# The rows of the first prompt group turned by DMA transposes instead of on TensorE, with the order of units and loads refitted

### What does this kernel compute?

```python
def _layer(x, mod, p, ctx_ckv=None, ctx_kr=None, rope=None):
    shift_a, scale_a, gate_a, shift_f, scale_f, gate_f = mod
    h = _rms(x, p['g_attn_pre']) * (1.0 + scale_a) + shift_a     # D_MODEL = 1024
    proj = h @ p['w_in']                                         # [cq 256 | ckv 128 | kr 32 | u 512 | v 512]
    ...
    u, v = jax.nn.gelu(proj[..., i2:i3]), jax.nn.gelu(proj[..., i3:])
    q = (_rms(cq, p['g_q']) @ p['w_uq']).reshape(B, T, MLA_HEADS, QK_NOPE + QK_ROPE)
    ckv = _rms(ckv, p['g_kv'])
    k, val = _expand_kv(ckv, kr, p['w_ukv'])      # latents: rotated, and the cached context ahead
    attn = _attend(q, k, val)                     # 8 heads
    sgu = _sgu(u, v, p['w_sgu'], p['b_sgu'], p['g_sgu'], p['beta_sgu'])
    mix = jnp.concatenate([attn, sgu], axis=-1) @ p['w_o']
    x = x + gate_a * _rms(mix, p['g_attn_post'])
    h = _rms(x, p['g_ffn_pre']) * (1.0 + scale_f) + shift_f
    f = jnp.square(jax.nn.relu(h @ p['w_ff1'])) @ p['w_ff2']
    x = x + gate_f * _rms(f, p['g_ffn_post'])
    return x, ckv, kr
```

### Which lines change?

- The P0 rows are turned by four DMA transposes on SyncE's queue, issued ahead of the broadcast of two gates; the eight `h.P0` units become eight `ht.P0` units, scaling in place on VectorE.
- The filling unit `fi.0`, two matmuls whose result nobody reads, is gone.
- The load of the P0 rows comes ahead of the modulation blocks 6, 4, 7 and 5; the weights of `v` and `u` come ahead of those too.
- Which engine copies the keys of a head out of PSUM is now named per head in ON_ACT (`Ke`, `Ko`). Before, VectorE copied the even and ScalarE the odd heads.
- WORK, ON_ACT and LOADS are otherwise reordered throughout.

```diff
 WORK = [
 ...
-    "park.4 V.S.6 vr.S vn.S.0 vn.S.1 pv.S.4.2 s.S.5.1 V.S.7 pv.S.5.0 vn.S.2 K.S.3.768 s.S.5.2 vn.S.3 m.4.0 sq.P0.0 park.5 pv.S.5.1 s.S.6.0 s.S.6.1 fi.0",
-    "V.S.8 sq.P0.1 sq.P0.2 pv.S.5.2 sq.P0.3 s.S.6.2 m.6.0 xr.P0 pv.S.6.0 s.S.6.3 m.5.0 sgu.S.0 sgu.S.1 pv.S.6.1 xn.P0.0 m.6.1 xn.P0.1 xn.P0.2 V.S.9 xn.P0.3",
-    "den.S.6 s.S.6.4 pv.S.6.2 pv.S.6.3 s.S.7.0 pv.S.6.4 s.S.7.1 h.P0.0 h.P0.1 h.P0.2 s.S.7.2 pv.S.7.0 pv.S.7.1 h.P0.3 h.P0.4 sgu.S.2 s.S.7.3 h.P0.5 m.7.0",
-    "h.P0.6 m.7.1 h.P0.7 s.S.7.4 pv.S.7.2 K.S.0.768 lat.P0.0 K.S.1.768 lat.P0.1 lat.P0.2 lat.P0.3 pv.S.7.3 s.S.0.3 pv.S.7.4 ms.P0 m.8.0 s.S.0.4 lr.P0",
+    "park.4 V.S.6 vr.S pv.S.4.2 vn.S.0 vn.S.1 s.S.5.1 vn.S.2 pv.S.5.0 K.S.3.768 V.S.7 vn.S.3 m.4.0 sq.P0.0 park.5 s.S.5.2 pv.S.5.1 s.S.6.0 V.S.8 s.S.6.1",
+    "m.6.0 pv.S.5.2 sq.P0.1 sq.P0.2 pv.S.6.0 sq.P0.3 s.S.6.2 s.S.6.3 xr.P0 sgu.S.0 m.5.0 pv.S.6.1 sgu.S.1 V.S.9 pv.S.6.2 xn.P0.0 xn.P0.1 m.6.1 xn.P0.2",
+    "xn.P0.3 den.S.6 m.7.0 pv.S.6.3 s.S.6.4 s.S.7.0 pv.S.6.4 ht.P0.0 s.S.7.1 pv.S.7.0 ht.P0.1 pv.S.7.1 ht.P0.2 ht.P0.3 ht.P0.4 ht.P0.5 s.S.7.2 s.S.7.3",
+    "m.7.1 ht.P0.6 ht.P0.7 pv.S.7.2 sgu.S.2 K.S.0.768 lat.P0.0 s.S.7.4 lat.P0.1 K.S.1.768 lat.P0.2 lat.P0.3 ms.P0 s.S.0.3 pv.S.7.3 m.8.0 pv.S.7.4 lr.P0",
 ...
 LOADS = [
-    "m.2 bs m.1 m.3 lat.0 lat.1 uqr c ctx x.O m.6 v ones m.4 u m.5 m.7 x.P0 m.10 m.8 m.9 m.11 o x.P1 r.S r.P0.0 w2.0 w1.1 w1.0 r.P0.1 w2.1 w1.3 w1.2 w2.3",
+    "m.2 bs m.1 m.3 lat.0 uqr lat.1 c ctx x.O v u ones x.P0 m.6 m.4 m.7 m.5 m.10 m.8 m.9 m.11 o x.P1 r.S r.P0.0 w1.0 w1.1 w2.1 r.P0.1 w2.0 w1.3 w2.2 w1.2",
 ...
+    def key_on_act(g, h, c0):
+
+        return on_act("%s.%s.%d.%d" % ("Ko" if h % 2 else "Ke", g, h // 2, c0))
+
 ...
         def latent(g, t):
-            if t == 0 and g == "P1":
+            if t == 0 and g == "P0":
+                assert ("u", "S", 3) in issued and ("lat", "S", 3) in issued
+            if t == 0 and g != "O":
                 pe.wait_ge(*h_dve.at((g, 7)))
-            if t == 0 and g != "P1":
+            if t == 0 and g == "O":
                 for kc in range(8):
                     pe.wait_ge(*turned_out("h.%s.%d" % (g, kc)).at(("h", g, kc)))
 ...
         def keys(g, p, c0):
             m, b = width(c0), bank("K.%s.%d.%d" % (g, p, c0))
+            own = [i for i in range(2) if not key_on_act(g, 2 * p + i, c0)]
+            if not own:
+                return
             dve.wait_ge(*b.full.at(("K", g, p, c0)))
             if g == "P0":
                 dve.wait_ge(*S[S_LAST % 2].full.at(("s", S_LAST)) if p == 3 else S[P0_V_LAST % 2].full.at(("s", P0_V_LAST)))
-            dve.tensor_copy(kT(g, 2 * p, c0, m)[0:64, :], b.ap[0:64, 0:m]).then_inc(b.out_dve.mark(("K", g, p, c0)))
+            for i in own:
+                last = dve.tensor_copy(kT(g, 2 * p + i, c0, m)[0:64, :], b.ap[64 * i:64 * i + 64, 0:m])
+            last.then_inc(b.out_dve.mark(("K", g, p, c0)))
 ...
         sp.dma_start(out=g_row[:, :], in_=g_rows).then_inc(g_row_in.mark("g", 16), 16)
+        turned_h("P0")
         for j in (4, 5):
             sp.wait_ge(*lat_dve.at(("O", "krb")))
             gate_spread_dma(j)
```

More of the change, by code:

```diff
@@ L62 @@
 WORK = [
[23 rows of a table removed]
[23 rows of a table added]
 ]
 ON_ACT = """
-V.P0.0 V.P0.2 V.P0.3 V.P1.1 V.P1.3 V.S.0 V.S.1 V.S.3 V.S.5 V.S.9 aT.P0.0 aT.P0.1 aT.P0.2 aT.P0.3 aT.P1.1 aT.P1.3 aT.S.1 aT.S.2 cT.P0.1 cT.P1.0 cT.P1.1
-cT.S.0 h.O.0 h.O.5 h.O.6 h.P0.3 h.P0.6 lat.O.0 lat.O.1 lat.O.2 lat.O.3 lat.P0.1 lat.P0.3 lat.P1.0 lat.P1.2 q.P0.2 q.P0.3 q.P1.1 q.P1.2 q.P1.3 q.P1.4
-q.P1.5 q.S.0 q.S.2 q.S.4 q.S.6
+Ke.P0.1.0 Ke.P1.3.0 Ke.S.0.0 Ke.S.0.768 Ke.S.3.0 Ke.S.3.768 Ko.P0.0.0 Ko.P0.2.0 Ko.P0.3.0 Ko.P1.0.0 Ko.P1.1.0 Ko.S.0.0 Ko.S.0.512 Ko.S.0.768 Ko.S.1.0
+Ko.S.1.512 Ko.S.2.0 Ko.S.2.768 V.P0.0 V.P0.1 V.P0.3 V.P1.2 V.S.0 V.S.1 V.S.3 V.S.5 V.S.9 aT.P0.0 aT.P0.1 aT.P0.2 aT.P1.1 aT.P1.3 aT.S.0 aT.S.2 cT.P1.0
+cT.P1.1 h.O.0 h.O.2 h.O.6 lat.O.0 lat.O.1 lat.O.2 lat.O.3 lat.P0.0 lat.P0.2 lat.P0.3 lat.P1.0 lat.P1.2 q.P0.0 q.P0.2 q.P0.3 q.P1.0 q.P1.1 q.P1.2
+q.P1.4 q.P1.6 q.S.3 q.S.4 q.S.6
 """.split()
 LOADS = [
-    "m.2 bs m.1 m.3 lat.0 lat.1 uqr c ctx x.O m.6 v ones m.4 u m.5 m.7 x.P0 m.10 m.8 m.9 m.11 o x.P1 r.S r.P0.0 w2.0 w1.1 w1.0 r.P0.1 w2.1 w1.3 w1.2 w2.3",
-    "w1.4 w2.2 w1.5 w2.4 w2.5 w1.6 w1.7 w2.6 w2.7",
+    "m.2 bs m.1 m.3 lat.0 uqr lat.1 c ctx x.O v u ones x.P0 m.6 m.4 m.7 m.5 m.10 m.8 m.9 m.11 o x.P1 r.S r.P0.0 w1.0 w1.1 w2.1 r.P0.1 w2.0 w1.3 w2.2 w1.2",
+    "w1.5 w2.4 w2.3 w1.4 w2.5 w1.6 w1.7 w2.6 w2.7",
 ]
@@ L592, in normal_h @@
                 pe.wait_ge(*xnb_dve.at((g, 3)))
-                if g == "P0":
-                    assert ("u", "S", 3) in issued and ("lat", "S", 3) in issued
             claim(b, ("h", g, kc))
@@ L696, in gate_v @@
             pe.wait_ge(*w_v_in.at("w"))
-            if g == "P1":
+            if g != "S":
                 pe.wait_ge(*h_dve.at((g, 7)))
-            if g == "P0":
-                for kc in range(8):
-                    pe.wait_ge(*turned_out("h.P0.%d" % kc).at(("h", g, kc)))
             for kc in range(8):
@@ L744, in scores @@
                     kb = bank("K.%s.%d.%d" % (g, h // 2, c0))
-                    pe.wait_ge(*(kb.out_act if h % 2 else kb.out_dve).at(("K", g, h // 2, c0)))
+                    pe.wait_ge(*(kb.out_act if key_on_act(g, h, c0) else kb.out_dve).at(("K", g, h // 2, c0)))
             if i == 3:
@@ L748, in scores @@
                 kb = bank("K.S.%d.768" % (h // 2))
-                pe.wait_ge(*(kb.out_act if h % 2 else kb.out_dve).at(("K", "S", h // 2, 768)))
+                pe.wait_ge(*(kb.out_act if key_on_act("S", h, 768) else kb.out_dve).at(("K", "S", h // 2, 768)))
             if g == "S":
@@ L985, in keys @@
             m, b = width(c0), bank("K.%s.%d.%d" % (g, p, c0))
+            own = [i for i in range(2) if key_on_act(g, 2 * p + i, c0)]
+            if not own:
+                return
             act.wait_ge(*b.full.at(("K", g, p, c0)))
@@ L988, in keys @@
                 act.wait_ge(*S[S_LAST % 2].full.at(("s", S_LAST)) if p == 3 else S[P0_V_LAST % 2].full.at(("s", P0_V_LAST)))
-            act.activation(out=kT(g, 2 * p + 1, c0, m)[0:64, :], in_=b.ap[64:128, 0:m], func=AF.Copy).then_inc(b.out_act.mark(("K", g, p, c0)))
+            for i in own:
+                last = act.activation(out=kT(g, 2 * p + i, c0, m)[0:64, :], in_=b.ap[64 * i:64 * i + 64, 0:m], func=AF.Copy)
+            last.then_inc(b.out_act.mark(("K", g, p, c0)))
         def values(g, k):
```

### What did one profiled run look like?

The page is one execution under the profiler, slowest core; times in us unless marked ns, Lnnn a source line. Parts: engine busy times, 40 slices in busy tenths (PEclk is TensorE's granted clock), DMA queues, the critical chain, the costliest instruction groups (busy, mean ns, idle before and its releaser), DMA issues.

```text
span 616.7 us, 13367 instructions; the slowest of 8 cores (611.3 to 616.7 us)
## 1 busy us (share of the span) xinstructions
PE 570.6 (93%) x4306; PEld 352.1 (57%) x4306; DVE 314.5 (51%) x725; ACT 289.3 (47%) x626; POOL 38.7 (6%) x83
## 2 busy tenths in 40 slices
PE   3698799978999999899999999999999999999996
PEld 1443355645445545555766666666666666667762
DVE  4716847648598886745224332533353253316341
ACT  3336989837676578535413321432342233214231
POOL 8110010000110010100100000000000000000000
PEclk9998999789999999899999999999999999999999
DMA  7999994994885289899990400130011002001001
GB/s 174 170 172 235 168 173 150 126 141 101 139 289 97 48 188 201 149 163 171 172 171 22 99 3 0 69 36 1 1 70 36 1 34 71 0 1 70 1 2 68
DMA packets 28335, 61.46 MB, mean 100 GB/s; under 512 B 16865, under 2 KB 18157, under 8 KB 24174
## 3 DMA queue, kind: packets, MB, share of 16 engines
q0 software_dynamic: 9072, 48.32, 41.5%
q1 hardware_dynamic: 19198, 12.29, 8.5%
HBM read 86.23 MB, written 6.96 MB: 151 GB/s over the span
## 4 chain that ended last, share of the span: by engine, by line
PE 75%; DMA 9%; issue 5%; ACT 4%; DVE 4%; POOL 2%; SPq 1%; DVEq 0%; ACTq 0%; POOLq 0%
PE ps L831 26%; PE ps L852 22%; DMA w_lat_bf<-w_lat 5%; PE ps L805 5%; PE ps L865 4%; DMA xfP<-xp 3%; PE ps L611 3%; PE ps L703 2%; PE ps L711 2%; PE ps L753 2%; PE ps L647 1%; PE ps L776 1%; SPq L1806 1%; PE ps L757 1%; PE ps L552 1%
## 5 line engine op out<-in xcount | busy, mean ns | idle before, releaser
L831 PE MATMUL ps<-h2T,w 128*128 128x256 bf16 x1536 | 195.4, 273 | 2.1 <-ACT rl L1084 1.4
L831 PEld LDWEIGHTS ps<-h2T,w 128*128 128x128 bf16 x1536 | 149.1, 98 | 56.0 <-issue 3.6
L1084 ACT ACTIVATE rl<-ps 128x256 f32<-128x256 f32 x192 | 73.5, 384 | 190.9 <-PE ps L831 179.4
L852 PE MATMUL ps<-w,hid 128*128 128x512 bf16 x640 | 160.2, 379 | 1.3 <-DVE hid L1578 1.3
L1578 DVE TENSOR_TENSOR hid<-rl 128x256 bf16<-128x256 f32 x166 | 69.9, 424 | 136.8 <-ACT rl L1084 129.1
L852 PEld LDWEIGHTS ps<-w,hid 128*128 128x128 bf16 x640 | 62.2, 98 | 49.5 <-issue 1.5
L1023 ACT ACTIVATE PT<-ps 128x1024 bf16<-128x1024 f32 x56 | 55.8, 1020 | 7.0 <-PE ps L753 5.9
L805 PE MATMUL ps<-w_o_bf,catT 128*128 128x512 bf16 x192 | 44.7, 379 | 1.8 <-issue 1.3
L1104 ACT ACTIVATE junk<-ps 128x512 bf16<-128x512 f32 x24 | 14.4, 602 | 37.3 <-PE ps L852 23.9
L805 PEld LDWEIGHTS ps<-w_o_bf,catT 128*128 128x128 bf16 x192 | 18.3, 98 | 21.1 <-issue 2.8
L865 PE MATMUL ps<-w,kept 128*128 128x512 bf16 x104 | 26.2, 379 | 0.0
(11 more groups left out here) (290 smaller groups left out, 680.8 us busy)
## 6 DMA issues: line engine op xcount, KB each, us to landing
w<-w_ff POOLq DMA_DIRECT2D x16, 1024.0 KB, 16.6
wmB<-w_mod POOLq DMA_DIRECT2D x8, 1024.0 KB, 17.6
wmA<-w_mod POOLq DMA_DIRECT2D x4, 1024.0 KB, 21.0
xfP<-xp POOLq DMA_DIRECT2D x8, 512.0 KB, 18.3
xfS<-xs POOLq DMA_DIRECT2D x4, 512.0 KB, 8.7
xfO<-xs POOLq DMA_DIRECT2D x4, 512.0 KB, 41.1
w_o_bf<-w_o POOLq DMA_DIRECT2D x1, 2048.0 KB, 17.6
x<-xs POOLq DMA_DIRECT2D x4, 512.0 KB, 6.9
```

The source lines that it names most:

```text
L831: mm = pe.matmul(b.ap[:, 0:256], w1[fc // 4][:, kc, (fc % 4) * 128:(fc % 4 + 1) * 128], h2T[sg % 2][:, kc, :], start=kc == 0, stop=kc == 7)
L852: mm = pe.matmul(b.ap, hid[r][:, i * 128:(i + 1) * 128], w2[fc // 4][:, fc % 4, half * 512:(half + 1) * 512], start=fc == 0, stop=fc == 31)
L1084: act.activation(out=rl[fc % 2][:, :], in_=b.ap[:, 0:256], func=AF.Relu).then_inc(b.out_act.mark(("f1", sg, fc)))
```

### What were the times without the change?

| | |
|---|---|
| median of three runs | 619.37 us |
| the profiled execution, its own time | 617.78 us |
| its span on the slowest core (core 5) | 616.7 us |
| spans of the eight cores | 611.3 to 616.7 us |
| busy TensorE | 570.6 us, 93% of the span |
| busy VectorE | 314.5 us, 51% |
| busy ScalarE | 289.3 us, 47% |
| share of TensorE in the chain that ended last | 75% |
| DMA, issue, ScalarE, VectorE in that chain | 9%, 5%, 4%, 4% |

### What was predicted before the run?

TensorE was taken to set the pace from about 119 to 125 us, and later nearly all work. Transposes 2.4 + filling unit 0.4 - late transposes 1 + order 1 = 2.8 us saved: 619.4 - 2.8 = 616.6 us, range 612.5 to 621.0.

### Did it help?

The kernel now needs 1.1% more time.

The changed kernel is slower: the ratio to the kernel before is 1.0113, 95% interval 1.008 to 1.0145, about 7 us. The forecast was 616.6 us, with a range up to 621.0.

What follows compares the result with a forecast made beforehand.

Steps and rivals of the forecast that it cites:

- a gain of about 1 us: Soon after the P0 transpose stage: the new order may save about 1 us of TensorE's standing time.
- one 3.08 us gap of TensorE: In the chain of waits before the change: TensorE stood 3.08 us soon after the P0 transpose stage.
- 0.4 us saved: On TensorE: the filling unit's two matmuls of 512 columns, estimated at 0.4 us, go.
- an early start hides the DMA transposes but for 1 us: P0 rows load earlier and the first tile goes once normalized, hiding most DMA delay; 1 us left for late transposes.
- The way to the slow side that the forecast named: VectorE stands before P0 scaling for some 12 us transposes; 5 us lost against 2.8 saved, 621.6 us; no separate chance.
- 2.4 us for the 32 transposes off TensorE: P0 rows on TensorE: 32 transposes go, each worth 0.075 us in the chain of waits, 2.4 us saved.

### Why was the prediction wrong?

- **The step that failed: the refitted orders.** The forecast counted the new order of units and loads as a gain of about 1 us, read off one 3.08 us gap of TensorE, and gave the order no price. That refit is the main cause of the slowdown. The gap is gone from the changed kernel, but more is lost elsewhere. With the P0 rows turned on TensorE again and all else of the change kept, the kernel took 627.2 us, 1.0138 of before (1.0113 to 1.0163), as slow as with the whole change (1.0113). The order of units alone, with loads and evictions as before, is at 1.0118 (1.0075 to 1.0161), about 7 us; the filling unit, which the forecast counted as 0.4 us saved, is left out there too, and what its absence costs was not measured by itself. The order of loads alone is at 1.0070, and the split of evictions and key copies alone at 1.0041. They don't simply add up.
- **What the new order of units does.** With that order alone, TensorE reaches many units before ScalarE or VectorE have served them, and waits a little each time, 2.2 us at most. Between 140 and 180 us its median busy time over the cores falls from 37.4 to 34.8 us, and between 180 and 210 us from 29.0 to 27.7 us: 2.6 + 1.3 = 3.9 us. Its clock is lower too, 0.81 on the mean against 0.92 between 115 and 140 us. Busy time times granted clock, an estimate of the work done at full speed, takes in both: it falls by 1.9 us from 115 to 140 us (19.4 before), by 3.1 us from 140 to 180 us (37.1 before) and by 2.8 us from 180 to 210 us (28.9 before). These 7.8 us are most of the 9.0 us by which the last `u` matmul of P1 starts later with that order (232.3 against 223.3 us). Which single move in the order costs most was not separated.
- **What the new loads do.** Modulation blocks 5 and 7 changed places, and with them the buffers: block 8 now takes over that of block 7, which is used until about 125 us, and not that of block 5, done at 112 us. It was issued at 126.8 us instead of 113.0, and TensorE waited 5.2 us for it in the kernel with only the loads reordered (4.3 to 7.2 us over the cores), about what that kernel lost (0.7%, 4.3 us). In the changed kernel the block is as late, issued at 125.7 us, but TensorE comes so late itself that only two cores wait, 1.0 us at most. The buffers are read from the source and the times from the traces; the swap wasn't run by itself.
- **Late transposes.** The forecast held that an early start hides the DMA transposes but for 1 us. That was too little. Loading the P0 rows earlier (at 71 us instead of 83) did not make the start early: VectorE normalized the first P0 tile at 117.0 us, and at 115.0 us before. Four transposes were then issued one behind the other from 117.9 us, 5.4 us in all, and the last landed after 5.0 us, not after the 3.3 us of P1. The scaling needs all four, so VectorE, in its fixed order, stood 5.9 us for them, and TensorE then 2.7 us for VectorE (2.3 to 3.1 us over the cores), against the 1 us of the forecast. The way to the slow side that the forecast named has this mechanism, with transposes of some 12 us and 5 us lost; its size was off, and it isn't what made the kernel slow, as the loss stayed with the transposes taken out.
- **Why the transposes gave nothing.** The forecast took 2.4 us for the 32 transposes off TensorE. The work did go, 34 matmuls fewer with the filling unit's two. But with the new loads in place, taking the transposes off TensorE moved the ratio from 1.0070 to 1.0076 in the old order of units and from 1.0138 to 1.0113 in the new one, both inside the intervals. In the traces the time is spent either way. In the old order of units, TensorE waited 2.8 to 5.5 us for the late rows and VectorE's work behind them, where without the transposes it waited 4.3 to 7.2 us for modulation block 8. In the new one it waited 2.3 to 3.1 us for the rows, where without the transposes it waited 0.9 to 3.1 us for block 8, and its mean clock from 115 to 140 us was 0.625 against 0.79. With block 8 as late as the new loads make it, a TensorE that is ready sooner waits for it. Whether the transposes would gain with the new order of units and the old loads was not run.
- **A clash that the forecast missed, and that the reordered loads avoid.** With the old loads and the old order of units the DMA transposes cost 2.8%: four took 23.3 us to issue, behind a modulation block that was issued 3 us before them and with two more issued among them, and TensorE waited 21.7 us. With the new loads, which hold these blocks back, they took 5.4 us and the ratio fell to 1.0076. The Trainium skill, page "Perfetto Trace Analysis", section "DMA Instruction — HWDGE (DVE, Sync)", says that the profiler shows such an instruction until its descriptors are all generated and the sequencer is free again, and that the DMA engines may start on them earlier, in particular when more are generated than the buffer holds. The trace can't tell these steps apart, but shows the whole: one transpose occupied SyncE's queue for 12.6 us, where 1.2 us is usual. What held it was not measured. Busy DMA engines alone don't explain it: in the changed kernel their share was 1.02 from 120 to 125 us, and all four were issued in 5.4 us.
- **The slow clock.** The forecast had no term for it. In the changed kernel the mean granted clock from 115 to 140 us is 0.625 against 0.92 before, half speed (the level of 1.2 GHz) for most of the stretch. It isn't the missing transposes alone: from 120 to 125 us the clock was 0.50, and still 0.53 with the P0 rows turned on TensorE in the new order, where the kernel before had 1.00. In all six kernels with the new order of units, none of which has the filling unit of the kernel before, it was 0.50 to 0.58 there. With 32 unread transposes put back on TensorE the mean rose to 0.72, but the kernel took 1.0183 of before instead of 1.0113. So buying the clock back with work gained nothing; what the slow clock itself costs stays open.

### What carries over to other kernels?

When a change comes with a refitted order, price the order as a change of its own: build the new mechanism in the old order and the old mechanism in the new order before believing either. A DMA transpose isn't priced by its landing time in another stretch but by what is in the DMA queues when it is issued, and by what stands behind its consumer in a fixed program order. Where buffers are given out by place in a list, a swap of two loads also changes whose last use a third one waits for. And when two ways to do a thing come out equal, look whether both end in a wait for the same late load: here TensorE's first product with one late block started at about 139 us either way.

### What did the runs show that was not expected?

- A DMA transpose of 128x1024 bf16 held SyncE's queue for 1.2 us in the kernel before (the P1 rows, from 182 us) and for up to 12.6 us with 1 MB loads issued just ahead of it and beside it, at a DMA share of 1.0. Landing then took up to 16.4 us against 3.1 to 3.5.
- The effects of order are strong and interact: in the old order of units the transposes cost 2.8% with one order of loads and nothing measurable with the other, though the same bytes are moved.
- The granted clock of the changed kernel was 0.50 in each 5 us from 115 to 135 us, though TensorE was busy for 4.59, 4.17, 2.38 and 4.92 of them. In the kernel before it was 0.52 from 115 to 120 us and back at 1.00 from 120 to 125 us. The last two of these stretches in the changed kernel:

```profile
125.00:130.00 5.00, 2.38 (x23) 1.11 (x20) 2.91 (x10) 2.09 (x3) 1.58 (x3) 0.50 0.47 29
130.00:135.00 5.00, 4.92 (x14) 2.05 (x15) 1.05 (x3) 1.54 (x2) 0.00 (x0) 0.50 0.99 146
```
